# Head 3's sample-state units of an mLSTM layer: run between the steps of the output projections instead of between its chunks

## The chip, the cores and the metric

One Trainium2 chip; the same program runs on its 8 cores with different data, and no core writes to another. The metric is device time in microseconds (us) of the slowest core. Five engines of a core appear below: TensorE (PE; its weight loads are shown apart as PEld), VectorE (DVE), ScalarE (ACT), GpSimd (POOL) and SyncE (SP). In this kernel the last two only issue transfers: POOL those that convert float32 to bfloat16 (all weights), SP the others.

## The reference

One layer with three gated branches (a pooling branch, an mLSTM with a matrix memory C, a cross-attention), whose sum goes through one output projection. There are 4 prompt sequences of 2048 tokens and 128 sample sequences of 8 new tokens. The change touches the mLSTM of the samples and the phase that merges the branches. Per head (4 heads, width 512) and per sequence:

```python
def mlstm_chunk_step(carry, inp):
    C0, n0, m0 = carry
    ...
    s = jnp.einsum('bhtd,bhsd->bhts', q, k) * dw
    num = jnp.einsum('bhts,bhsd->bhtd', s, v) + inter_w[..., None] * jnp.einsum('bhvk,bhtk->bhtv', C0, q)
    den = jnp.sum(s, axis=-1) + inter_w * jnp.einsum('bhk,bhtk->bht', n0, q)
    h = num / jnp.maximum(jnp.abs(den), jnp.exp(-m))[..., None]
    ...
    C_new = decay[..., None, None] * C0 + jnp.einsum('bhs,bhsv,bhsk->bhvk', w, v, k)
...
yb = (jax.nn.sigmoid(o) * hb.astype(dt) * jax.nn.silu(z)) @ w_br_mlstm
merged = jax.nn.sigmoid(ga) * ya + jax.nn.sigmoid(gb) * yb + jax.nn.sigmoid(gc) * yc
y = x + rmsnorm(merged @ w_out, g_post)
```

## The kernel before

A core has 1024 prompt tokens (8 tiles of 128 rows) and 16 sample sequences of 8 tokens (tile 8), so 9 row tiles (`NT`). The normalised input `hT` stays in SBUF. The phases, in order: normalisation, memory keys, pooling branch, cross-attention, then the four mLSTM heads, then the merge of the branches, then the output projection.

**One head (lines 898 to 1065).** Eight prefix chunks, then five projections (k, v, q, o, z) of 9 steps each (a step is one row tile: 16 matmuls that accumulate in one PSUM bank, and one evacuation into `R3`), then the chunk loop of line 1001 over the 8 prompt tiles. A chunk is a chain that goes to and fro between TensorE, ScalarE and VectorE. Then the head's state is transposed (`identf`, line 1050) and stored (`Cp`).

**The sample part of a head (`make_sample`, line 791)** is made of `pre` (transposes of q and k, three small loads of which VectorE needs one, and the load of the first state), 16 units and `post` (normaliser, transpose, store to `yin`). Unit j handles sample sequence j: SP loads 1 MB of state `sC` into one of two float32 buffers `f8`; ScalarE casts it; TensorE makes 16 transposes in groups of 4, each group copied out by ScalarE; 4 matmuls add into bank 7; 4 more matmuls make the update, which VectorE adds into the `f8` buffer; SP stores that buffer to `Cs` (1 MB). The load of state j+1 is issued at the start of unit j, and it waits until the store of unit j-1 has ended, since it reuses that buffer.

Units of heads 0 to 2 are put in a list `pending` at the end of their head, and `hook` (line 893) takes one from it after every third projection step of the next head. Head 3 has no next head: its `pre` is placed ahead of its own chunk loop (line 996), two units follow each chunk (line 1038) and `post` follows the loop (line 1045). There the samples' q, k, v and gates are read from `R3`, tile 9.

**The merge (lines 1077 to 1112)** runs for 4 column blocks `db` and in each for 3 branches `bidx` (pooling, mLSTM, attention). A branch loads two weights (POOL, `load_w`), and has 9 steps. In a step SP loads the branch's input tile `yin` (256 KB for branches 0 and 2, 512 KB for branch 1) into one of six bfloat16 buffers `b4`; TensorE makes 16 gate matmuls (`hT` by `W[sg]`); ScalarE applies the sigmoid; TensorE makes 8 or 16 branch matmuls (`yin` by `W[sw]`), and VectorE multiplies and adds. Four weight buffers serve in turn: W0, W1, a part of `R3` and `arena`. Branch 1 reads from `yin` tile 8 what head 3's `post` has stored.

**What sets the order.** There is no scheduler: every engine executes its instructions in the order in which the code records them, and SP and POOL issue their transfers in that order. An instruction whose data or buffer isn't ready holds back everything behind it on its engine. `b4` and `f8` buffers are handed out in turn (`alloc_b`, six; `alloc_f`, two), so a step that takes three buffers and a unit that takes four decide together how early the next `yin` load finds a free one. All recorded operations show line 52 in the profile.

Of the kernel before, what the change touches and what calls it, by code (L numbers as in the profile page):

```python
# [9 lines left out]
ALU = mybir.AluOpType  # L10
# [211 lines left out]
def build():  # L222
# [32 lines left out]
    with ExitStack() as es:  # L255
        P = Prog(nc, es)
# [5 lines left out]
        R3 = sb("R3", [128, 4, NT + 1, 512], BF16)  # L262
# [27 lines left out]
        wj = sb("wj", [128, 16], F32)  # L290
# [60 lines left out]
        try:  # L351
# [106 lines left out]
            def r3k(slot, i):  # L458
                return ("R3", slot, i)
# [330 lines left out]

            def make_sample(h):
                si_ = 8 + (h % 2)
                ch = 16
                stt = {}

                def issue_c0(j_):
# [4 lines left out]
                def pre():  # L801
                    bank = 4 + rr("q", 2)
                    transposes(bank, [R3[:, 0, si_, c * 128:(c + 1) * 128] for c in range(4)] + [R3[:, 1, si_, c * 128:(c + 1) * 128] for c in range(4)],
                               identb, reads=[r3k(0, si_), r3k(1, si_), "identb"])
# [7 lines left out]
                    P.c("dve", lambda e: e.tensor_scalar(out=kp_s[:], in0=R3[:, 1, si_, :], scalar1=wall[:, ch, h:h + 1], scalar2=None, op0=ALU.mult),  # L812
                        reads=[r3k(1, si_), "wall"], writes=["kp_s"])
# [5 lines left out]
                    P.c("dve", lambda e: e.scalar_tensor_tensor(out=b4[bj][:, 0:512], in0=R3[:, 0, si_, :], scalar=dall[:, ch, h:h + 1],  # L819
                                                                in1=n0e, op0=ALU.mult, op1=ALU.mult, accum_out=rr_s[:, 2:3]),  # L820
                        reads=[r3k(0, si_), "dall", "f8_%d" % fe], writes=["b4_%d" % bj, "rrs2"])
                    stt["nxt"] = issue_c0(0)

                def unit(j):
# [21 lines left out]
                    def fnum(e):  # L846
                        ins = None
                        if j == 0:
                            e.matmul(ps[7][:], lhsT=PT_s[:], rhs=R3[:, 2, si_, :], start=True, stop=False)
# [4 lines left out]
                    P.c("pe", fnum, reads=["PT_s", r3k(2, si_), "b4_%d" % bm] + [("b4c", bct, kc) for kc in range(4)], writes=["ps7"])  # L854
# [3 lines left out]
                    P.c("dve", lambda e: e.tensor_scalar(out=b4[bkj][:, 0:512], in0=R3[:, 1, si_, :], scalar1=wj[:, 0:1], scalar2=None,  # L858
                                                         op0=ALU.mult), reads=[r3k(1, si_), "wj"], writes=["b4_%d" % bkj])
                    for vc in range(4):  # L860
                        bank = rr("p", 4)
                        mm_group(bank, [R3[:, 2, si_, vc * 128:(vc + 1) * 128]], [b4[bkj][:, 0:512]], 512, reads=[r3k(2, si_), "b4_%d" % bkj])
# [7 lines left out]
                def post():  # L870
# [14 lines left out]
                    P.c("dve", lambda e: e.scalar_tensor_tensor(out=b4[by][:, 0:512], in0=ps[7][:], scalar=rr_s[:, 1:2],  # L885
                                                                in1=R3[:, 3, si_, :], op0=ALU.mult, op1=ALU.mult),
                        reads=["ps7", "rrs1", r3k(3, si_)], writes=[("b4q", by, 0)])
                    to_featmajor([b4[by][:, c * 128:(c + 1) * 128] for c in range(4)], [("b4q", by, 0)], 4, 8 + h * 4, 8)
# [9 lines left out]
            for h in range(4):  # L898
# [95 lines left out]
                if h > 0:  # L994
                    posts[h - 1]()
                if h == 3:
                    pre_, unit_, post_ = make_sample(h)
                    pre_()
                    for j_ in range(16):
                        pending.append(lambda j_=j_, unit_=unit_: unit_(j_))  # L1000
                for i in range(8):
# [35 lines left out]
                    state_update(ch, kp, ["kp"], R3[:, 2, i, :], [r3k(2, i)], i == 7)  # L1037
                    if h == 3:
                        for _ in range(2):
                            if pending:  # L1040
                                pending.pop(0)()
                if h == 3:
                    while pending:
                        pending.pop(0)()
                    post_()
                _ck("F%dm" % h)
# [13 lines left out]
                if h < 3:  # L1060
                    pre_, unit_, post_ = make_sample(h)
                    pre_()
                    posts[h] = post_
                    for j_ in range(16):
                        pending.append(lambda j_=j_, unit_=unit_: unit_(j_))

# [10 lines left out]
            for db in range(4):  # L1077
                for bidx, (wsrc, kc0, nk, gname) in enumerate(br):
                    sw = load_w(wsrc, 0, nk, db * 512, 512)
                    sg = load_w(w_in, 0, KC, OFF[gname] + db * 512, 512)  # L1080
                    for i in range(NT):
                        bi = alloc_b()
                        yt = b4[bi]
# [170 lines left out]
```

How the kernel before makes its waits and increments, by code:

```python
        def run(e, eng):  # L155
            waited = {}
            for op in prog.ops[e]:
                ws = []
                if op.pre is not None:
                    ws.append(op.pre)
                for dd in op.deps:
                    ws.append(dd.ev)
                best = {}
                for (s, v) in ws:
                    k = id(s)
                    if v > best.get(k, (None, 0))[1]:
                        best[k] = (s, v)
                for k, (s, v) in best.items():
                    if waited.get(k, 0) < v:
                        eng.wait_ge(s, v)
                        waited[k] = v
                if op.fn is None:
                    continue
                ins = op.fn(eng)
                if op.kind == "d":
                    ins.then_inc(op.ev[0], 16)
                elif op.ev is not None:
                    ins.then_inc(op.ev[0], 1)
```

## Time and profile before

| | us |
|---|---|
| runs of the kernel before | 4015.32 and 4238.47, median 4126.89 |
| the profiled execution, device time | 4034.66 |
| its span on the slowest core (core 6) | 4033.1 |
| spans of cores 0 to 3 | 3919.8 to 3945.8 |
| spans of cores 4 to 7 | 4024.9 to 4033.1 |
| PE, DVE, ACT busy | 2774.5, 940.6, 861.4 |

Times in the rows below are us from the start of the span unless marked ns. In a row of the timeline come start, duration, engine, the operation with its output and input names (buffer numbers left out), the count of instructions merged in the row, and in square brackets how long the engine was idle before and what ended that. SPq and POOL rows with DMA_DIRECT2D are issues of transfers, not the transfers. `s_f` is an `f8` buffer, `s_b` a `b4` buffer, `ps` a PSUM bank.

### The profile page before, as it was taken

The page shows a single profiled execution, that of the slowest core. Times are in us where ns is not written, and L with a number is a line of the kernel's source. Part 1 is how long each engine was busy: PE and PEld are TensorE (multiplying, and loading weights), DVE is VectorE, ACT ScalarE, POOL GpSimd, SP SyncE. Part 2 cuts the span into 40 slices and gives each one's busy share as a digit, 9 for nine tenths or more (in the row PEclk, how much of TensorE's full clock was granted, in tenths as well). Part 3 has the DMA queues.
Part 4 walks back from the last instruction along what each step waited for, and adds up shares of the span by engine and source line. Part 5 has one row for each costly group of instructions (what it writes and reads, how often), then busy time and mean ns, then how long its engine had stood idle before and what let it go on. Part 6 is the DMA issues. An engine that isn't in the chain of part 4 may idle for free.

```text
span 4033.1 us, 38204 instructions; the slowest of 8 cores (3919.8 to 4033.1 us)
## 1 busy us (share of the span) xinstructions
PE 2774.5 (69%) x13830; PEld 1338.7 (33%) x13830; DVE 940.6 (23%) x1635; ACT 861.4 (21%) x1191; POOL 95.0 (2%) x105
## 2 busy tenths in 40 slices
PE   1544787443389668875688747887446989898848
PEld 1322343222234233332333323333223434343413
DVE  2100111443311221313213231222342111121213
ACT  2111211222110212233122321323342010101111
POOL 0000000000000000000000000000000000000000
PEclk9977878555599678886789868888667989898969
DMA  7544421143614313652137512464446655647274
GB/s 168 108 91 97 78 52 24 26 76 63 112 42 63 49 62 85 157 140 63 65 101 158 141 43 79 105 167 116 144 162 147 120 106 110 114 100 125 66 160 168
DMA packets 245686, 408.65 MB, mean 101 GB/s; under 512 B 12504, under 2 KB 138088, under 8 KB 240238
## 3 DMA queue, kind: packets, MB, share of 16 engines
q0 software_dynamic: 128464, 136.60, 25.3%
q1 hardware_dynamic: 117038, 269.61, 20.2%
q8 instruction: 114, 1.87, 0.2%
q14 instruction: 70, 0.57, 0.0%
HBM read 440.86 MB, written 102.37 MB: 135 GB/s over the span
## 4 chain that ended last, share of the span: by engine, by line
PE 61%; DMA 11%; ACT 10%; DVE 9%; issue 7%; DVEq 0%; SPq 0%; ACTq 0%; another core or an unknown queue 0%; POOL 0%; POOLq 0%
PE ps L52 61%; ACT s_b L52 8%; DMA s_b<-yin 3%; DVE s_b L52 3%; DVE s_gbc L52 2%; DVE s_mx L52 2%; DMA s_b<-hps 1%; DMA s_W<-w_out 1%; DMA s_W<-w_in 1%; DVE s_f L52 1%; ACT s_qkT L52 1%; DMA pools<-s_f 1%; DMA Cp<-s_f 1%; DMA Cs<-s_f 0%; DMA s_W<-w_kv 0%
## 5 line engine op out<-in xcount | busy, mean ns | idle before, releaser
L52 PE MATMUL ps<-s_W,s_hT 128*128 128x512 bf16 x4896 | 1106.4, 387 | 4.1 <-DVE s_nst L52 2.5
L52 PE MATMUL ps<-s_identb,s_b 128*128 128x128 bf16 x2136 | 248.4, 279 | 658.6 <-DVE s_b L52 444.0
L52 PEld LDWEIGHTS ps<-s_W,s_hT 128*128 128x128 bf16 x4896 | 486.8, 100 | 617.8 <-issue 72.4
L52 PE MATMUL ps<-s_W,s_b 128*128 128x512 bf16 x1920 | 456.6, 395 | 179.5 <-DMA s_b<-hps 55.7
L52 PEld LDWEIGHTS ps<-s_identb,s_b 128*128 128x128 bf16 x2136 | 185.1, 125 | 735.7 <-issue 728.5
L52 PEld LDWEIGHTS ps<-s_W,s_b 128*128 128x128 bf16 x1920 | 190.5, 101 | 421.4 <-issue 220.4
L52 ACT ACTIVATE s_b<-ps 128x512 bf16<-128x512 f32 x180 | 107.5, 597 | 897.2 <-PE ps L52 897.2
L52 DVE SCALAR_TENSOR_TENSOR s_f<-s_f,s_dsall,ps 128x512 f32<-128x512 f32 x256 | 174.3, 743 | 510.0 <-PE ps L52 506.9
L52 PE MATMUL ps<-s_b,s_b 128*128 128x512 bf16 (+1 forms) x512 | 165.1, 470 | 104.5 <-ACT s_b L52 103.5
L52 PE MATMUL ps<-s_R,s_b 128*128 128x512 bf16 x864 | 203.0, 388 | 22.6 <-DMA s_b<-yin 22.6
L52 ACT ACTIVATE s_b<-ps,s_dsall 128x512 bf16<-128x512 bf16 x256 | 162.1, 683 | 249.3 <-PE ps L52 247.7
L52 PE MATMUL ps<-s_arena,s_hT 128*128 128x512 bf16 x864 | 201.2, 387 | 0.0
L52 ACT COPY s_b<-ps 128x512 bf16<-128x512 bf16 (+1 forms) x122 | 92.7, 760 | 333.2 <-PE ps L52 325.7
L52 ACT ACTIVATE s_R<-ps 128x512 bf16<-128x512 f32 x108 | 64.4, 596 | 351.6 <-PE ps L52 351.5
L52 DVE TENSOR_TENSOR s_b<-ps,s_b 128x512 f32<-128x512 f32 x72 | 49.8, 692 | 367.5 <-PE ps L52 367.5
L52 ACT CAST s_b<-s_f 128x2048 bf16<-128x2048 f32 x64 | 120.9, 1889 | 41.4 <-DMA s_f<-sC 33.1
L52 PEld LDWEIGHTS ps<-s_R,s_b 128*128 128x128 bf16 x864 | 85.4, 99 | 129.9 <-issue 32.1
L52 DVE CAST s_R<-ps 128x512 bf16<-128x512 f32 x81 | 56.0, 692 | 281.6 <-PE ps L52 281.6
L52 PEld LDWEIGHTS ps<-s_arena,s_hT 128*128 128x128 bf16 x864 | 86.1, 100 | 106.6 <-issue 8.9
L52 PE MATMUL ps<-s_b,s_R 128*128 128x512 bf16 x256 | 111.5, 584 | 0.0
L52 PEld LDWEIGHTS ps<-s_b,s_b 128*128 128x128 bf16 x512 | 52.2, 116 | 177.0 <-issue 157.3
L52 DVE SCALAR_TENSOR_TENSOR s_gbc<-s_gbc,s_dall,ps 128x512 f32<-128x512 f32 x128 | 95.7, 748 | 57.3 <-PE ps L52 44.5
(192 smaller groups left out, 1684.6 us busy)
## 6 DMA issues: line engine op xcount, KB each, us to landing
s_W<-w_in POOLq DMA_DIRECT2D x34, 2048.0 KB, 24.1
s_f<-sC SPq DMA_DIRECT2D x64, 1024.0 KB
Cs<-s_f SPq DMA_DIRECT2D x64, 1024.0 KB
s_b<-hps SPq DMA_DIRECT2D x42, 512.0 KB
s_f<-xm SPq DMA_DIRECT2D x18, 1024.0 KB
s_b<-yin SPq DMA_DIRECT2D x72, 256.0 KB
s_b<-yin SPq DMA_DIRECT2D x36, 512.0 KB
s_arena<-w_in POOLq DMA_DIRECT2D x6, 2048.0 KB, 33.2
```

The costliest lines, as they stand in the source:

```text
L52: ins = getattr(eng, name)(*a, **k)
```

## The change

`make_sample` takes a source argument. For head 3 the four sample tiles (q, k, v, gates) are copied at the end of the head from `R3` to `Cb`, a buffer that the chunk loop no longer needs, and `pre`, the units and `post` read them there. `pre` now follows the chunk loop, and head 3's 16 units go into `pending` as the other heads' do. In the merge each step of the first column block takes one unit ahead of itself: 9 in branch 0, 7 in branch 1; ahead of branch 1's last step comes `post`.

```diff
-                if h == 3:
-                    pre_, unit_, post_ = make_sample(h)
-                    pre_()
-                    for j_ in range(16):
-                        pending.append(lambda j_=j_, unit_=unit_: unit_(j_))
                 for i in range(8):
...
-                    if h == 3:
-                        for _ in range(2):
-                            if pending:
-                                pending.pop(0)()
-                if h == 3:
-                    while pending:
-                        pending.pop(0)()
-                    post_()
...
                 if h < 3:
                     pre_, unit_, post_ = make_sample(h)
-                    pre_()
-                    posts[h] = post_
-                    for j_ in range(16):
-                        pending.append(lambda j_=j_, unit_=unit_: unit_(j_))
+                else:
+                    for s_ in range(4):
+                        if s_ % 2 == 0:
+                            P.c("act", lambda e: e.copy(out=Cb[:, s_, :], in_=R3[:, s_, 9, :]), reads=[r3k(s_, 9)], writes=[("SQ", s_), "Cb"])
+                        else:
+                            P.c("dve", lambda e: e.tensor_copy(out=Cb[:, s_, :], in_=R3[:, s_, 9, :]), reads=[r3k(s_, 9)], writes=[("SQ", s_), "Cb"])
+                    pre_, unit_, post_ = make_sample(h, src=Cb)
+                pre_()
+                posts[h] = post_
+                for j_ in range(16):
+                    pending.append(lambda j_=j_, unit_=unit_: unit_(j_))
...
                     for i in range(NT):
+                        if db == 0 and bidx == 1 and i == 8:
+                            while pending:
+                                pending.pop(0)()
+                            posts[3]()
+                        elif pending:
+                            pending.pop(0)()
                         bi = alloc_b()
```

SP's order at the start of the merge, before: the `Cp` stores of head 3 and then one `yin` load after the other (buffers 0, 2, 4 in turn).

```order
L52 DMA Cp<-s_f_0 128x512
L52 DMA np_<-s_nout 4x128
L52 DMA s_b_0<-yin 128x1024
L52 DMA s_b_2<-yin 128x1024
L52 DMA s_b_4<-yin 128x1024
L52 DMA s_b_0<-yin 128x1024
```

And with the change:

```order
L52 DMA s_f_0<-sC 128x4x512
L52 DMA Cs<-s_f_1 128x4x512
L52 DMA s_b_4<-yin 128x1024
L52 DMA s_f_1<-sC 128x4x512
L52 DMA Cs<-s_f_0 128x4x512
L52 DMA s_b_4<-yin 128x1024
```

Each `yin` load now stands right behind a unit's 1 MB store, and in branch 0 all of them use the same buffer, number 4.

TensorE's order in the merge, before (branch 0 and the first step of branch 1):

```order
L52 MATMUL ps<-s_W,s_hT 128x512 x16
L52 MATMUL ps<-s_W,s_b_4 128x512 x8
L52 MATMUL ps<-s_arena,s_hT 128x512 x16
L52 MATMUL ps<-s_R,s_b_0 128x512 x16
```

With the change, the last step of branch 0 and the first of branch 1:

```order
L52 MATMUL ps<-s_identb,s_b_0 128x128 x16
L52 MATMUL ps<-s_b_1,s_b_2 128x512 x4
L52 MATMUL ps<-s_b_3,s_Cb 128x512 x4
L52 MATMUL ps<-s_W,s_hT 128x512 x16
L52 MATMUL ps<-s_W,s_b_4 128x512 x8
L52 MATMUL ps<-s_identb,s_b_0 128x128 x16
L52 MATMUL ps<-s_b_1,s_b_2 128x512 x4
L52 MATMUL ps<-s_b_3,s_Cb 128x512 x4
L52 MATMUL ps<-s_arena,s_hT 128x512 x16
L52 MATMUL ps<-s_R,s_b_4 128x512 x16
```

A unit's 24 small pieces of work (16 transposes, 4 and 4 matmuls) stand ahead of each step's 16 gate matmuls, and the 8 or 16 branch matmuls end it.

## Rows read from the trace of the kernel before

**Rows 1.** The page: busy time by engine, and the chain that ended last.
```profile
PE 2774.5 (69%) x13830; PEld 1338.7 (33%) x13830; DVE 940.6 (23%) x1635; ACT 861.4 (21%) x1191; POOL 95.0 (2%) x105
PE 61%; DMA 11%; ACT 10%; DVE 9%; issue 7%; DVEq 0%; SPq 0%; ACTq 0%; another core or an unknown queue 0%; POOL 0%; POOLq 0%
```

**Rows 2.** Stretches: length, busy by engine (count), PE's granted clock, DMA share, GB/s.
```profile
2324.36:2437.07 112.71, 50.96 (x278) 26.45 (x279) 42.08 (x88) 29.44 (x40) 0.00 (x0) 0.62 0.12 34
2819.27:3064.82 245.55, 121.56 (x682) 62.32 (x682) 101.56 (x209) 100.90 (x122) 0.00 (x0) 0.64 0.47 154
3086.88:3205.66 118.78, 118.10 (x537) 52.92 (x538) 20.07 (x29) 11.34 (x19) 4.02 (x4) 0.98 0.56 111
```

**Rows 3.** Timeline after head 2's chunks: the first state load, then the small load's arrival.
```profile
2444.90 0.43 SPq L52 DMA_DIRECT2D s_f<-sC  x1
...
2450.23 0.75 DVE L52 SCALAR_TENSOR_TENSOR s_b<-s_R,s_dall,s_f 128x512 bf16<-128x512 bf16 x1 [5.34 <-DMA s_f<-sn]
```

**Rows 4.** Timeline in head 3's last stretch: post, state transposes, weights, first merge step.
```profile
3060.21 0.44 PE L52 MATMUL ps<-s_kp_s,s_rowmb 128*16 128x512 bf16 x1
...
3064.44 0.59 PE L52 MATMUL ps<-s_identb,s_b 128*128 128x128 bf16 x4 [3.68 <-DVE s_b L52]
3064.82 3.07 PE L52 MATMUL ps<-s_identf,s_gbc 128*128 128x128 f32 x16
3065.00 1.14 POOL L52 DMA_DIRECT2D s_R<-wbm  x1 [259.06 <-DVE s_b L52]
...
3086.88 3.57 PE L52 MATMUL ps<-s_W,s_b 128*128 128x512 bf16 x8 [15.43 <-DMA s_b<-yin]
```

**Rows 5.** Timeline in head 1's q projection: one unit on TensorE, then projection matmuls.
```profile
1650.26 0.61 PE L52 MATMUL ps<-s_identb,s_b 128*128 128x128 bf16 x8
...
1656.43 11.03 PE L52 MATMUL ps<-s_W,s_hT 128*128 128x512 bf16 x48
```

**Rows 6.** Timeline in head 1's z projection: a unit's end, its store, the next unit.
```profile
1786.20 1.87 PE L52 MATMUL ps<-s_b,s_b 128*128 128x512 bf16 x4 [0.93 <-ACT s_b L52]
...
1789.57 11.04 PE L52 MATMUL ps<-s_W,s_hT 128*128 128x512 bf16 x48
...
1791.39 0.38 SPq L52 DMA_DIRECT2D Cs<-s_f  x1
...
1795.71 0.37 SPq L52 DMA_DIRECT2D s_f<-sC  x1
...
1801.25 1.89 ACT L52 CAST s_b<-s_f 128x2048 bf16<-128x2048 f32 x1
...
1803.28 0.61 PE L52 MATMUL ps<-s_identb,s_b 128*128 128x128 bf16 x8 [2.68 <-ACT s_b L52]
...
1806.69 0.59 PE L52 MATMUL ps<-s_b,s_b 128*128 128x512 bf16 x1 [0.93 <-ACT s_b L52]
```

**Rows 7.** DMA rate in 40 slices of 0.3 us from 1790 to 1802.
```profile
GB/s 0 0 0 0 0 0 0 116 362 403 389 396 369 382 362 403 307 62 0 0 0 0 61 225 89 198 341 382 389 423 410 403 369 184 21 0 0 0 0 0
```

**Rows 8.** Issues by POOL and SP while a weight load runs (issued at 1651.08).
```profile
1651.08 1.14 POOL L52 DMA_DIRECT2D s_W<-w_in  x1 [53.60 <-PE ps L52]
...
1658.25 0.38 SPq L52 DMA_DIRECT2D Cs<-s_f  x1
1669.70 0.37 SPq L52 DMA_DIRECT2D s_f<-sC  x1
```

**Rows 9.** Issues in the merge's first 220 us: KB each, median us to landing.
```profile
s_W<-w_in POOLq DMA_DIRECT2D x2, 2048.0 KB, 36.3
```

**Rows 10.** Timeline: one branch-0 step of the merge on TensorE.
```profile
3095.84 3.62 PE L52 MATMUL ps<-s_W,s_hT 128*128 128x512 bf16 x16
...
3099.29 1.89 PE L52 MATMUL ps<-s_W,s_b 128*128 128x512 bf16 x8
```

**Rows 11.** Chain in the merge: start, length, what.
```profile
3139.25 10.70 DMA s_b<-yin
...
3205.70 12.12 DMA s_b<-yin
```

More of the change, by code:

```diff
@@ L789, in build, with make_sample @@
             posts = {}
-            def make_sample(h):
+            def make_sample(h, src=None):
                 si_ = 8 + (h % 2)
@@ L794, in make_sample @@
                 stt = {}
+                if src is None:
+                    SQ = lambda s_: R3[:, s_, si_, :]
+                    sqk = lambda s_: r3k(s_, si_)
+                else:
+                    SQ = lambda s_: src[:, s_, :]
+                    sqk = lambda s_: ("SQ", s_)
                 def issue_c0(j_):
@@ L802, in pre @@
                     bank = 4 + rr("q", 2)
-                    transposes(bank, [R3[:, 0, si_, c * 128:(c + 1) * 128] for c in range(4)] + [R3[:, 1, si_, c * 128:(c + 1) * 128] for c in range(4)],
-                               identb, reads=[r3k(0, si_), r3k(1, si_), "identb"])
+                    transposes(bank, [SQ(0)[:, c * 128:(c + 1) * 128] for c in range(4)] + [SQ(1)[:, c * 128:(c + 1) * 128] for c in range(4)],
+                               identb, reads=[sqk(0), sqk(1), "identb"])
                     P.c("act", lambda e: e.copy(out=qk_s[:, 0:1024], in_=psb[bank][:, 0:1024]), reads=["ps%d" % bank], writes=["qk_s"])
@@ L811, in pre @@
                         reads=["ps%d" % bank, "wall", "ub"], writes=["PT_s"])
-                    P.c("dve", lambda e: e.tensor_scalar(out=kp_s[:], in0=R3[:, 1, si_, :], scalar1=wall[:, ch, h:h + 1], scalar2=None, op0=ALU.mult),
-                        reads=[r3k(1, si_), "wall"], writes=["kp_s"])
+                    P.c("dve", lambda e: e.tensor_scalar(out=kp_s[:], in0=SQ(1), scalar1=wall[:, ch, h:h + 1], scalar2=None, op0=ALU.mult),
+                        reads=[sqk(1), "wall"], writes=["kp_s"])
                     ld("sp", n0[:], sn[:, h, :], ["n0"])
@@ L818, in pre @@
                     bj = alloc_b()
-                    P.c("dve", lambda e: e.scalar_tensor_tensor(out=b4[bj][:, 0:512], in0=R3[:, 0, si_, :], scalar=dall[:, ch, h:h + 1],
+                    P.c("dve", lambda e: e.scalar_tensor_tensor(out=b4[bj][:, 0:512], in0=SQ(0), scalar=dall[:, ch, h:h + 1],
                                                                 in1=n0e, op0=ALU.mult, op1=ALU.mult, accum_out=rr_s[:, 2:3]),
-                        reads=[r3k(0, si_), "dall", "f8_%d" % fe], writes=["b4_%d" % bj, "rrs2"])
+                        reads=[sqk(0), "dall", "f8_%d" % fe], writes=["b4_%d" % bj, "rrs2"])
                     stt["nxt"] = issue_c0(0)
@@ L848, in fnum @@
                         if j == 0:
-                            e.matmul(ps[7][:], lhsT=PT_s[:], rhs=R3[:, 2, si_, :], start=True, stop=False)
+                            e.matmul(ps[7][:], lhsT=PT_s[:], rhs=SQ(2), start=True, stop=False)
                         for c in range(4):
@@ L853, in fnum @@
                         return ins
-                    P.c("pe", fnum, reads=["PT_s", r3k(2, si_), "b4_%d" % bm] + [("b4c", bct, kc) for kc in range(4)], writes=["ps7"])
+                    P.c("pe", fnum, reads=["PT_s", sqk(2), "b4_%d" % bm] + [("b4c", bct, kc) for kc in range(4)], writes=["ps7"])
                     P.c("dve", lambda e: e.tensor_tensor(out=wj[:, 0:1], in0=wall[:, ch, h:h + 1], in1=rowm[:, j:j + 1], op=ALU.mult),
@@ L857, in unit @@
                     bkj = alloc_b()
-                    P.c("dve", lambda e: e.tensor_scalar(out=b4[bkj][:, 0:512], in0=R3[:, 1, si_, :], scalar1=wj[:, 0:1], scalar2=None,
-                                                         op0=ALU.mult), reads=[r3k(1, si_), "wj"], writes=["b4_%d" % bkj])
+                    P.c("dve", lambda e: e.tensor_scalar(out=b4[bkj][:, 0:512], in0=SQ(1), scalar1=wj[:, 0:1], scalar2=None,
+                                                         op0=ALU.mult), reads=[sqk(1), "wj"], writes=["b4_%d" % bkj])
                     for vc in range(4):
                         bank = rr("p", 4)
-                        mm_group(bank, [R3[:, 2, si_, vc * 128:(vc + 1) * 128]], [b4[bkj][:, 0:512]], 512, reads=[r3k(2, si_), "b4_%d" % bkj])
+                        mm_group(bank, [SQ(2)[:, vc * 128:(vc + 1) * 128]], [b4[bkj][:, 0:512]], 512, reads=[sqk(2), "b4_%d" % bkj])
                         P.c("dve", lambda e: e.scalar_tensor_tensor(
@@ L885, in post @@
                     P.c("dve", lambda e: e.scalar_tensor_tensor(out=b4[by][:, 0:512], in0=ps[7][:], scalar=rr_s[:, 1:2],
-                                                                in1=R3[:, 3, si_, :], op0=ALU.mult, op1=ALU.mult),
-                        reads=["ps7", "rrs1", r3k(3, si_)], writes=[("b4q", by, 0)])
+                                                                in1=SQ(3), op0=ALU.mult, op1=ALU.mult),
+                        reads=["ps7", "rrs1", sqk(3)], writes=[("b4q", by, 0)])
                     to_featmajor([b4[by][:, c * 128:(c + 1) * 128] for c in range(4)], [("b4q", by, 0)], 4, 8 + h * 4, 8)
@@ L1061, in build @@
                     pre_, unit_, post_ = make_sample(h)
-                    pre_()
-                    posts[h] = post_
-                    for j_ in range(16):
-                        pending.append(lambda j_=j_, unit_=unit_: unit_(j_))
+                else:
+                    for s_ in range(4):
+                        if s_ % 2 == 0:
+                            P.c("act", lambda e: e.copy(out=Cb[:, s_, :], in_=R3[:, s_, 9, :]), reads=[r3k(s_, 9)], writes=[("SQ", s_), "Cb"])
+                        else:
+                            P.c("dve", lambda e: e.tensor_copy(out=Cb[:, s_, :], in_=R3[:, s_, 9, :]), reads=[r3k(s_, 9)], writes=[("SQ", s_), "Cb"])
[4 more added lines that the diff above has]
+                    pending.append(lambda j_=j_, unit_=unit_: unit_(j_))
             _ck("F")
```

## The prediction

> **What bounds the kernel now.** I read the page's busy shares and its chain first. TensorE is busy 69% of the span and carries 61% of the chain that ended last [rows 1], so an edit pays if it takes TensorE's idle time out of a stage, and costs if it puts idle time into a stage where TensorE had none. The table of stretches shows both kinds of stage. Head 3's chunk loop with its 16 units, from the last matmuls of head 2's part to the transposes of head 3's state, takes 245.55 us with TensorE busy 121.56 of them. The same stretch of head 2, chunks alone, takes 112.71 with 50.96 busy: a bare chain, in which three engines wait for each other. The merge's first 17 steps (from the first branch matmul to the end of the mLSTM branch) take 118.78 us, and TensorE is busy in 118.10 of them. The granted clock is 0.64, 0.62 and 0.98 [rows 2]. So the work leaves a stage that is half idle, at a low clock, and enters one that is full.
>
> **What is removed.** The chunk loop of head 3 should fall to head 2's length: 245.55 - 112.71 = 132.8 us saved [rows 2]. (Both stretches hold one `post`; after the change head 2's `post` is still there, and head 3's has moved.)
>
> **The head of the merge.** Before, the first branch matmul comes 3086.88 - 3064.82 = 22 us after the state transposes, and its last wait, 15.43 us, is for the `yin` load [rows 4]. With the change the copies to `Cb`, `pre` and unit 0 stand between. In head 2 `pre` follows the state transposes directly: its state load is issued 2444.90 - 2437.07 = 7.8 us after them [rows 2, 3]. The weights for branch 1 (to `R3` and `arena`) become free to load at about that moment, as they did at 3065.00 [rows 4], so the state load runs beside a weight load. The trace has the price of 1 MB in that case: a store issued at 1658.25 holds the next load until 1669.70, 11.4 us; without a weight load the same takes 1795.71 - 1791.39 = 4.3 [rows 6, 8]. So the state is there 7.8 + 11.4 = 19 us after the transposes; cast 1.9, unit 6.8 (below): 28. Then the gate matmuls start, the unit's store is issued 1.8 later, takes 11.4, and the `yin` load behind it about 2.5 (a quarter of 1 MB): 28 + 16 = 44 us. Against 22 before: +22.
>
> **One unit on TensorE.** From its first transposes to the first projection matmul: 1656.43 - 1650.26 = 6.2 us [rows 5]. Where the clock is low, 1806.69 - 1803.28 = 3.4 to the first of the 8 matmuls and 1789.57 - 1786.20 = 3.4 for those 8: 6.8 [rows 6]. I take 6.8, because a step will now contain a wait.
>
> **The wait in each step.** This is the term that decides. After the unit, TensorE goes on with 16 gate matmuls, 3099.29 - 3095.84 = 3.45 us [rows 10], and then needs `yin`. Before, up to three `yin` loads were under way ahead of their steps. Now the load of step i stands in SP's queue behind the store of unit i. That store is issued 1791.39 - 1789.57 = 1.8 us after the gate matmuls start, since it waits for VectorE's last addition, and it is over 4.3 us later [rows 6]. The 0.3 us slices show 1 MB moving in about 2.9 us at 380 to 400 GB/s [rows 7]; at that rate 256 KB behind it need 0.7 us and 512 KB 1.35. With 0.3 for the second issue `yin` is there 1.8 + 4.3 + 0.3 + 0.7 = 7.1 us after the gate matmuls began, or 7.8 in branch 1. They cover 3.45, so TensorE stands still for some 4 us in every one of the 15 steps that follow. What hides the unit's DMA in the other heads is 48 projection matmuls, 11 us, with no load to wait for [rows 6]; here that cover is gone.
>
> That a later load waits for an earlier store is the one thing here that no row shows: both issues of a pair end late together. The Trainium skill ("DMA: Bandwidth & Descriptors", section on queues, rings and completion order) says that each DMA engine takes descriptors in ring order, and that SP owns one ring on each engine; by that rule the 7.1 stands. If instead both shared the engines evenly, `yin` would be there after about 5 us, the steps would be 2 to 3 us shorter and the sum some 35 us smaller. No run here shows which.
>
> **A step's length.** Branch 0: unit 6.8, 7.1 until `yin`, 8 branch matmuls. These take 8 x 0.216 = 1.7 us at the upper of the two levels (3.45 us for 16 [rows 10]) and 3.4 at the lower one (3.37 for 8 [rows 6]). After a wait of 4 us I take 2.6, the middle. Sum 16.5. Branch 1: 6.8 + 7.8 + 4.9 (16 matmuls, between 3.45 and 6.7) = 19.5. ScalarE's cast of the next state, 1.9 us, lies beside TensorE's wait, and the state itself is early: its load is issued about 6 us into a step and is used in the next but one.
>
> **Weight loads in flight.** A pair of 2 MB weights lands up to 36.3 us after its issue [rows 9]. The first pair covers the head of the merge and almost nothing after it (2 us). The next pair is issued when branch 0 ends and so lies over 1.5 steps of branch 1; each gets 11.4 - 4.3 = 7 us more for the store and some 3 for the load: +15.
>
> **The last two steps.** Step 7 of branch 1 has no unit left: 8 us. Ahead of step 8 comes `post`, 3064.44 - 3060.21 = 4.2 us to its transposes [rows 4]; then a copy, a store to `yin` (4.3 is 1 MB's; I take 2.5) and the load of the same data: about 12.5 us until it is there, and 3.45 for the branch matmuls: 16.
>
> **The sum.** From the first branch matmul to the end of branch 1: 8 x 16.5 + 2 + 7 x 19.5 + 15 + 8 + 16 = 309.5 us, where there were 118.8 [rows 2]: +190.7. With -132.8 and +22 that is +80 us. On the profiled execution's 4034.66 us: **4115 us**, 2.0% slower. The two runs shown are 4015.32 and 4238.47, so their median of 4126.89 is no better base than that execution, which lies 0.5% above the faster of them; 2%, about what a measurement of this kernel can tell from no change, is 81 us.
>
> The copies to `Cb` I cost at nothing: four of 128x512, two on ScalarE and two on VectorE, beside the 27 us that the state load and its store take at the head of the merge; uncovered they would be one or two us. The merge's later branches keep their order, so I leave them alone. The waits for `yin` at the seams of the branches (10.70 and 12.12 us [rows 11]) arise from a weight load issued just then, and the second of them stays.
>
> **Rivals.**
> (a) *`yin` is hidden after all, and the units cost only TensorE's own work.* For it: the gate matmuls run at the lower clock after a unit and last up to 6.7 us, which is almost the 7.1. Against it: if they are slow, the step is longer by as much. The floor of a step is 6.2 + 3.45 + 1.7 and 0.8 for the part of the cast that sticks out, 12.1; in branch 1 13.1. Sum 8 x 12.1 + 7 x 13.1 + 8 + 12 = 209, that is +90; with -132.8 and a head of the merge that costs only 15: -28 us, 4007. This is the case on the other side: not slower. It decides if `yin` lands within 4 us of the gate matmuls' start.
> (b) *The clock stays low through the 16 steps, and weight loads hurt more steps.* Branch matmuls 3.4 and 6.8: steps of 17.3 and 21.4, with 25 us for weight loads and 30 for the head of the merge: 8 x 17.3 + 2 + 7 x 21.4 + 25 + 24 = 339, so 339 - 118.8 - 132.8 + 30 = +117: 4152. For it: the chunk stages, broken up by waits, have a granted clock of 0.62 to 0.64 [rows 2]. Against it: a step holds 16 matmuls in a row. The Trainium skill ("TensorE: Matmul & The Clock Gate", part 1) says that the throttled state is the default and activity releases it, which leaves this open.
> (c) *Faster by over 2%.* From (a), the wait of 10.70 us at the first seam would have to go too, and 40 us more. I see no place for that.
> (d) *The change doesn't do what it says.* The order of instructions shows the move, so there is nothing here for it.
>
> **How the numbers follow.** The forecast mechanism (a `yin` wait of 2 to 5 us per step, +45 to +110) 0.55; (a) 0.2; (b) 0.22, up to +155; (c) 0.03. The range leaves out the lower half of (a) and the tail of (b): 4012 to 4185. Slower by over 2% (above +81) are 0.27 of the forecast's 0.55 and nearly all of (b): 0.48; faster 0.04; within 2%: 0.48. So the sign is what I am surer of (some 0.78 for slower at all), not that it passes 2%.
>
> **What would show it.** In the changed kernel: head 3's chunk loop at about 113 us with its `post`, some 14 a chunk; a repeating group in the merge's first 17 steps with TensorE idle 3 to 4 us, ended by the DMA of `yin`; a `Cs` issue 1.8 us after each block of gate matmuls and a `yin` issue 0.4 later; steps of 16 to 17 us in branch 0 and 19 to 20 in branch 1, some 27 beside weight loads; a granted clock of 0.7 to 0.85. Wrong if the steps are near 12 and 13 us, which is (a), if TensorE waits for ScalarE's cast rather than for `yin`, or if the loop of chunks does not shrink by 130.

## The result, and the profile after

| | before | after |
|---|---|---|
| median | 4033.41 us (10 runs) | 4128.18 us (11 runs) |
| lowest | 3963.59 us | 4088.74 us |
| profiled execution | 4034.66 us | 4099.15 us |

The changed kernel takes 1.0291 times the time of the kernel before (95% interval 1.0223 to 1.0359): slower. One of the two executions behind the median of 4126.89 us that stood ahead of the prediction fell in a state of the chip in which one die is slower, and the ratio leaves such executions out. Ten executions put the kernel before at 4033.41, next to the one on which the sum was made. The medians of the table are 94.8 us apart, the two profiled executions 64.5.

The page of the changed kernel answers [rows 1]: less of the chain is TensorE (59%), more is DMA (12%).

```profile
PE 2771.0 (68%) x13595; PEld 1342.2 (33%) x13830; DVE 941.0 (23%) x1637; ACT 861.7 (21%) x1193; POOL 95.0 (2%) x105
PE 59%; DMA 12%; DVE 10%; ACT 9%; issue 8%; SPq 1%; DVEq 0%; ACTq 0%; another core or an unknown queue 0%; POOL 0%; POOLq 0%
```

The table of stretches of the changed kernel (core 4, the slowest) answers [rows 2]; columns as there. The first stretch is head 3's chunk loop, the second the head of the merge, the third the merge's first 17 steps after their first gate matmuls, and the last reaches from head 2's `post` to the first store of the merged block. I call this last one **the stage**; it is the measure for all experiments below.

```profile
2803.20:2916.08 112.88, 48.94 (x272) 26.41 (x279) 42.07 (x88) 29.44 (x40) 0.00 (x0) 0.62 0.11 33
2916.08:2962.58 46.50, 15.37 (x69) 8.80 (x71) 6.28 (x14) 12.58 (x15) 2.28 (x2) 0.57 0.94 189
2962.58:3280.26 317.68, 197.06 (x838) 83.81 (x856) 71.29 (x135) 73.99 (x93) 2.01 (x2) 0.81 0.44 130
2803.20:3328.09 524.89, 308.16 (x1394) 140.36 (x1422) 132.94 (x257) 122.63 (x160) 6.80 (x7) 0.76 0.43 112
```

The same stage in the kernel before:

```profile
2819.27:3248.21 428.94, 284.22 (x1422) 136.50 (x1422) 132.41 (x255) 122.45 (x158) 6.77 (x7) 0.77 0.54 138
```

The chunk loop shrank from 245.55 to 112.88 us. The merge's first 17 steps became 317.68 us, of which TensorE is busy 197. The 118.78 us of [rows 2] are not the same stretch: in the kernel before, the attention branch, whose gate matmuls read `s_W`, begins at 3195.09, so that row runs two steps too far. The 17 steps take 108.21 us there:

```profile
3195.09 3.62 PE L52 MATMUL ps<-s_W,s_hT 128*128 128x512 bf16 x16
```

```profile
3086.88:3195.09 108.21, 107.53 (x488) 48.16 (x489) 17.30 (x25) 10.15 (x17) 2.01 (x2) 0.98 0.54 111
```

Over the stage the instructions are nearly the same (1422 weight loads in both); TensorE is busy 24 us longer for them, and the DMA share falls from 0.54 to 0.43. The stage differs from core to core: over the eight cores of each trace it takes 412.9 to 437.9 us before (median 424.9) and 519.3 to 532.1 after (median 521.6). So a difference of 10 or 20 us between single cores of two runs can be scatter, and the medians of eight cores stand in a table at the end of the experiments. What lies outside the stage has a median of 3558 us before and 3545 after, so these two traces show no loss there.

The timeline of one step of branch 0 shows where the time goes (start, duration, engine, operation, and what ended the idle time before it):

```profile
3065.78 3.57 PE L52 MATMUL ps<-s_W,s_b 128*128 128x512 bf16 x8 [4.24 <-DMA s_b<-yin]
3069.14 1.06 PE L52 MATMUL ps<-s_identb,s_b 128*128 128x128 bf16 x8
...
3072.80 1.02 PE L52 MATMUL ps<-s_b,s_b 128*128 128x512 bf16 x4 [1.01 <-ACT s_b L52]
...
3075.04 3.61 PE L52 MATMUL ps<-s_W,s_hT 128*128 128x512 bf16 x15 [0.36 <-DVE s_f L52]
3076.94 0.38 SPq L52 DMA_DIRECT2D Cs<-s_f  x1
3077.47 0.39 SPq L52 DMA_DIRECT2D s_b<-yin  x1
...
3081.86 0.37 SPq L52 DMA_DIRECT2D s_f<-sC  x1
...
3082.75 1.87 PE L52 MATMUL ps<-s_W,s_b 128*128 128x512 bf16 x4 [4.10 <-DMA s_b<-yin]
```

The branch matmuls stand 16.97 us apart. The store is issued 1.90 us after the gate matmuls begin, the `yin` load 0.53 later, and its data are there 7.7 us after that beginning, when TensorE has stood still for 4.10. The waits of TensorE for `yin` ahead of instructions between 3087 and 3205 before (first row), and between 2962 and 3280 after (second row), as total, times, longest:

```profile
PE ps L52 <- DMA s_b<-yin: 16.1, 2, 15.4
```

```profile
PE ps L52 <- DMA s_b<-yin: 98.3, 17, 16.0
```

In both rows one wait is that of the first branch matmul, at the head of the merge: 15.4 us before [rows 4], 14.4 after. The steps behind it waited 0.7 us in all before and 83.9 us in 16 waits after. That is most of what the stage lost.

On the changed kernel's chain the long waits are where two weights are loading: at the head of the merge and at the start of branch 1.

```profile
2946.11 16.12 DMA s_b<-yin
...
3112.48 17.04 DMA s_b<-yin
```

### The profile page after: what moved, and what is told of

The parts are those of the page before. It is cut to its first block, busy times and chain, and to the rows that moved or that the text cites. A ratio compares the mean times of both kernels' runs of the same rounds, so it can differ in the third digit from the quotient of the medians.

```text
span 4097.6 us, 38003 instructions; the slowest of 8 cores (4018.9 to 4097.6 us)
## 1 busy us (share of the span) xinstructions
PE 2771.0 (68%) x13595; PEld 1342.2 (33%) x13830; DVE 941.0 (23%) x1637; ACT 861.7 (21%) x1193; POOL 95.0 (2%) x105
## 4 chain that ended last, share of the span: by engine, by line
PE 59%; DMA 12%; DVE 10%; ACT 9%; issue 8%; SPq 1%; DVEq 0%; ACTq 0%; another core or an unknown queue 0%; POOL 0%; POOLq 0%
PE ps L52 59%; ACT s_b L52 8%; DMA s_b<-yin 5%; DVE s_b L52 3%; DVE s_gbc L52 2%; DVE s_mx L52 2%; DVE s_f L52 2%; DMA s_b<-hps 1%; DMA s_W<-w_out 1%; DMA s_W<-w_in 1%; ACT s_qkT L52 1%; DMA s_f<-xm 1%; SPq L52 1%; DMA s_wpg<-wpg 0%; DMA s_W<-w_kv 0%
## 5 line engine op out<-in xcount | busy, mean ns | idle before, releaser
L52 PE MATMUL ps<-s_R,s_b 128*128 128x512 bf16 x852 | 218.7, 410 | 66.4 <-DMA s_b<-yin 65.4
L52 PE MATMUL ps<-s_b,s_b 128*128 128x512 bf16 (+1 forms) x485 | 153.8, 461 | 112.3 <-ACT s_b L52 112.1
L52 PE MATMUL ps<-s_qkT 128*128 128x128 bf16 x128 | 18.5, 297 | 144.1 <-ACT s_qkT L52 144.1
```

Source lines behind the costliest of these rows:

```text
L52: ins = getattr(eng, name)(*a, **k)
```

## The experiments

**What the units cost where they stand.** `units_out` leaves head 3's 16 units out of the changed kernel, and with them the update and store of head 3's sample states and their share of the sample outputs.

```diff
-                for j_ in range(16):
+                for j_ in range(16 if h < 3 else 0):
                     pending.append(...)
```

> The changed kernel without head 3's 16 units (it leaves out the update and the store of head 3's sample states and their share of the sample outputs; pre and post stay). It prices the units where each kernel has them. The prediction's theory (steps lengthened by the unit and by a wait for yin, from 5.2 and 6.9 us to 17.1 and 20.2): the merge's first 17 steps return to about 120 us, some 200 less than in the changed kernel, the time is about 3905 us, 0.97 of the kernel before. The units then cost 6.8 us each in the chunk loop and 12 to 13 in the merge. Rival (something outside the merge was made slower by the move): the time stays above 0.985 of the kernel before.

Measured: 0.9619 of the kernel before (0.9516 to 0.9722), 3905.83 us. The stage (last matmuls of head 2 to the merge's first store) and its first part, the chunk loop:

```profile
2851.30:3146.86 295.56, 218.24 (x1037) 103.24 (x1037) 77.24 (x145) 53.45 (x80) 6.78 (x7) 0.81 0.41 87
2851.30:2964.04 112.74, 50.69 (x279) 26.43 (x279) 42.07 (x88) 29.51 (x40) 0.00 (x0) 0.59 0.08 28
```

So the stage without units takes 295.6 us, with them in the chunk loop 428.9, in the merge 524.9. A unit costs (428.9 - 295.6) / 16 = 8.3 us in the loop and (524.9 - 295.6) / 16 = 14.3 in the merge (8.2 and 14.2 by the medians of eight cores), where 6.8 and 12 to 13 were expected. The loss is in this stage, and nothing outside it was slowed down enough to keep the time above the rival's 0.985. The units were not free in the chunk loop either: each lengthened it by more than its own 6.8 us on TensorE, idle gaps or not. The merge charges 6 us more.

**Is it the wait for `yin`?** `yin_first` issues the load ahead of the step's unit.

```diff
+                        bi = alloc_b()
+                        yt = b4[bi]
+                        P.d("sp", ...yin...)
                         if pending:
                             pending.pop(0)()
-                        bi = alloc_b()
-                        yt = b4[bi]
-                        P.d("sp", ...yin...)
```

> The changed kernel with each yin load issued ahead of the step's unit and not behind it; nothing else moves. Theory of the wait behind the store: the wait of 4 to 5 us in 15 steps goes, steps of 12 to 13 us in branch 0 and 13 to 15 in branch 1 (17.1 and 20.2 now), some 65 to 75 us less in all: ratio to the kernel before 1.005 to 1.015. Rival (the step is as long as the units' own transfers of 2 MB need, or the low clock fills it): steps stay above 16 us, ratio above 1.022.

Measured: 1.0034 (0.997 to 1.0098). The stage, and three steps' first transposes:

```profile
2811.21:3261.99 450.78, 295.66 (x1422) 135.77 (x1422) 132.92 (x257) 122.99 (x160) 6.78 (x7) 0.78 0.51 130
```

```profile
3016.67 0.61 PE L52 MATMUL ps<-s_identb,s_b 128*128 128x128 bf16 x8 [0.90 <-ACT s_b L52]
...
3028.36 0.61 PE L52 MATMUL ps<-s_identb,s_b 128*128 128x128 bf16 x8 [0.90 <-ACT s_b L52]
...
3041.22 0.61 PE L52 MATMUL ps<-s_identb,s_b 128*128 128x128 bf16 x8 [0.90 <-ACT s_b L52]
```

Steps of branch 0 now take 11.69 and 12.86 us in turn, and the stage 74 us less than in the changed kernel (80 by the medians of eight cores): the wait for `yin` was most of the loss. The ratio is a little better than the 1.005 to 1.015 expected. The 0.90 us left are the end of ScalarE's cast. In the shorter step 11.69 - 5.2 = 6.5 us are one unit's own chain on TensorE, these 0.90 with it. The stage still takes 17 us more than in the kernel before (by the medians), and this kernel's chain shows a second term:

```profile
2951.53 19.09 DMA Cs<-s_f
2970.69 17.57 DMA s_f<-sC
...
3086.15 16.89 DMA Cs<-s_f
3103.11 14.23 DMA s_f<-sC
```

Both pairs lie beside a pair of weight loads (issued at 2932 and 3079).

**Does the load wait for the store's bytes?** `swap` issues both at the same moment in the other order; the load is made to wait for the same additions as the store.

```diff
-  store Cs(j); load yin (no wait for the additions)
+  load yin, reads=[... , ("f8c", fi, 0..3)]; store Cs(j)
```

> The changed kernel with the yin load and the unit's 1 MB store exchanged in SP's queue; the yin load waits for the same additions as the store, so it is issued at the same moment, now 0.4 us ahead of the store. If a later load waits behind the bytes of an earlier store (queue in order): yin is there 4 to 5 us after the gate matmuls start and not 7.5, the wait falls from 4.2 us to about 1.5, steps shorten by 2 to 3 us, 30 to 45 us in all: ratio 1.018 to 1.022. If the two share the DMA engines evenly and the yin load's time is its own latency: no change of the step beyond 0.7 us, ratio 1.026 to 1.029.

Measured: 1.0138 (1.0004 to 1.0271), stage 475.65 us, 49 less than the changed kernel. The ratio's interval holds both forecasts, so the stage has to tell them apart. Its timeline:

```profile
3096.06 4.51 PE L52 MATMUL ps<-s_W,s_hT 128*128 128x512 bf16 x16
3097.95 0.33 SPq L52 DMA_DIRECT2D s_b<-yin  x1
3098.33 0.54 SPq L52 DMA_DIRECT2D Cs<-s_f  x1
3101.69 1.89 PE L52 MATMUL ps<-s_W,s_b 128*128 128x512 bf16 x8 [1.12 <-DMA s_b<-yin]
...
3114.82 3.50 PE L52 MATMUL ps<-s_W,s_b 128*128 128x512 bf16 x8 [2.34 <-DMA s_b<-yin]
```

256 KB issued ahead of the store are there after 3.7 us, behind it after 5.3 (3077.47 to 3082.75), and they are issued 0.5 us earlier: 5.6 us after the gate matmuls began and not 7.7. So the load comes 2.1 us earlier, and the wait falls from 4.1 to between 1.1 and 2.3. The steps shorten by more, to 13.1 to 14.5 us from 16.97: after the shorter wait the 8 branch matmuls take 1.7 to 3.3 us where they took 3.4. That fits the 49 us of 16 steps. In the changed kernel `yin` did not overtake: the store was over at 3081.86 at the latest (the next `sC` load waits for it), the load 0.9 us later, though it has a quarter of the bytes. But this does not prove a strict queue: the load gains 1.5 us in flight, half of the 2.9 us in which 1 MB moves [rows 7], and 5.6 us lies between the 4 to 5 expected of a strict queue and the 7 or more of no effect. The rest of the wait is the late issue and the load's own 3.7 us, which `yin_first` takes out.

**Can a unit overlap with the step at all?** `interleave` is `yin_first` with the gate matmuls in four groups between and behind the unit's groups of transposes.

```diff
                     for kc in range(4):
                         transposes(...); P.c("act", ...copy out...)
+                        if gate is not None and kc > 0:
+                            gate(kc - 1)
+                    if gate is not None:
+                        gate(3)
```

> yin_first, and the 16 gate matmuls of a step split into four groups that stand between and behind the unit's four groups of transposes, so that TensorE has work while ScalarE copies a group out. Theory (a unit's 6.2 to 6.8 us on TensorE contain some 3 us of waiting for ScalarE, in the chunk loop as in the merge, and that is why moving it whole wins nothing): steps of 9.5 to 11 us in branch 0 and 10.5 to 12 in branch 1, 30 to 45 us less than yin_first; ratio to the kernel before 0.99 to 1.0. Rival (the two state buffers bound the step: load, cast, unit, store in turn): steps stay at 12 or more, no gain over yin_first.

Measured: 0.9977 (0.9893 to 1.006), stage 439.87 us: 11 less than `yin_first`, not 30 to 45. The trace fits the rival: in a stretch without weight loads the next cast waits for its state, whose load was issued only when the store before had ended.

```profile
3049.25 0.38 SPq L52 DMA_DIRECT2D Cs<-s_f  x1
...
3051.82 1.90 ACT L52 CAST s_b<-s_f 128x2048 bf16<-128x2048 f32 x1 [5.87 <-DMA s_f<-sC]
...
3053.86 1.01 PE L52 MATMUL ps<-s_identb,s_b 128*128 128x128 bf16 x8 [4.63 <-ACT s_b L52]
...
3055.96 0.37 SPq L52 DMA_DIRECT2D s_f<-sC  x1
```

The next load goes out 6.7 us after the store, into the buffer that the store has emptied.

**More time per transfer.** `spread` does the mLSTM branch last in the first column block and takes units in two of three steps; `spread_interleave` adds the interleaving, `spread_early` the early load of one weight in the chunk loop.

```diff
-                for bidx, (...) in enumerate(br):
+                for bidx, (...) in enumerate([br[0], br[2], br[1]] if db == 0 else br):
...
+                        if pending and (bidx * NT + i) % 3 != 2:
+                            pending.pop(0)()
```

> The changed kernel with the mLSTM branch done last in the first column block, the units taken in two of three of the 26 steps before its last one, and each yin load issued ahead of the step's unit. Units stay whole on TensorE. Theory: each unit still costs its 6.5 us chain; what is won over yin_first is that the store, load and weight transfers get half as much time again, so the waits of 17 to 19 us for states beside the weight loads (four in yin_first) shrink: 15 to 30 us less than yin_first, ratio to the kernel before 0.995 to 1.0. Rival (transfers were not what held the steps): no gain, ratio 1.003 or more.

> spread, and the unit's transposes interleaved with the step's gate matmuls as in interleave. If the pause between a store and the next load beside weight loads was all that hid the gain of interleaving, the unit's TensorE time falls to about 4 us: 35 us less than interleave, ratio to the kernel before 0.985 to 0.99. If the unit's chain through ScalarE and VectorE bounds the step even so: within 10 us of interleave, ratio 0.996.

> spread_interleave, and one of the two weights of the merge's second branch (the gate weights, whose buffer is free) is loaded during head 3's chunk loop, where the DMA engines are nearly idle. Theory (the head of the merge, 46 us from the state transposes to the first branch matmul, and the first steps wait for transfers that share the engines with two weights of 2 MB): 5 to 15 us less than spread_interleave. Rival (one weight alone is enough to keep the engines full during the head): 0 to 4 us.

Measured: `spread` 1.0089 (1.0043 to 1.0135), stage 455.07 us; no gain over `yin_first`, so the rival's forecast. `spread_interleave` and `spread_early` have no ratio; the stage of the former took 443.18 us in its trace, within 10 us of `interleave`, as its second alternative said. Its waits for `yin` between 2985 and 3320, and one of them, show why more room did not help: the load of a step without a unit stands right behind the last unit's store, and only 16 gate matmuls cover it.

```profile
PE ps L52 <- DMA s_b<-yin: 57.6, 13, 8.7
```

```profile
3063.37 0.38 SPq L52 DMA_DIRECT2D Cs<-s_f  x1
...
3063.90 1.46 SPq L52 DMA_DIRECT2D s_b<-yin  x2
...
3070.49 3.16 PE L52 MATMUL ps<-s_W,s_b 128*128 128x512 bf16 x8 [3.69 <-DMA s_b<-yin]
```

What the early weight is worth stays open.

**A third state buffer.** In the merge `gbc`, 8 KB a partition, holds nothing. `yin_first_3buf` and `interleave_3buf` use it as a third buffer and load each state two units ahead.

```diff
+                    f8.append(gbc); NFV[0] = 3
...
-                    stt["nxt"] = issue_c0(0)
+                    stt["nxt"] = [issue_c0(0), issue_c0(1)]
```

> yin_first with a third 1 MB state buffer for head 3's units (gbc, 8 KB a partition, which holds nothing in the merge) and each state loaded two units ahead. Theory (beside weight loads a store takes 11 to 19 us and the next state's load waits for it, since there are two buffers): the waits for Cs and sC, about 50 us on yin_first's chain, fall to 20 to 30; plain steps stay at 11.7 us; ratio to the kernel before 0.995 to 1.0. Rival (the DMA engines themselves are full then, buffers don't matter): ratio 1.003 as yin_first.

> interleave with the same third state buffer and states loaded two units ahead. Theory (interleave's plain steps of 14 to 16 us are bound by the two state buffers: store 4.7 to 6.2, load 6, cast 1.9, then the unit): steps fall to 9 to 11 us in branch 0 and 11 to 12 in branch 1, 45 to 60 us less than interleave; ratio to the kernel before 0.982 to 0.987. Rival (ScalarE's and VectorE's chain or the DMA rate bounds the step): within 10 us of yin_first_3buf.

Measured: 1.0009 (0.9965 to 1.0053) and 0.9974 (0.9932 to 1.0016); stages, in this order:

```profile
2813.80:3243.72 429.92, 293.25 (x1422) 134.83 (x1422) 132.88 (x257) 122.67 (x160) 6.77 (x7) 0.80 0.55 137
```

```profile
2852.94:3282.75 429.81, 277.31 (x1394) 132.50 (x1422) 132.88 (x257) 125.93 (x160) 6.78 (x7) 0.79 0.57 138
```

The buffer took 21 and 10 us off the stage (13 and 14 by the medians of eight cores), and both are level with the kernel before. The first ends just above its forecast of 0.995 to 1.0, the second well short of its 0.982 to 0.987. On the second's chain three of the four long waits beside weight loads are for `yin` now, which again goes out behind a store:

```profile
2997.98 17.83 DMA s_b<-yin
3019.48 17.70 DMA s_b<-yin
3116.98 19.23 DMA Cs<-s_f
3138.80 17.58 DMA s_b<-yin
```

**The `yin` load ahead of the store.** `ahead` is `interleave_3buf` with each `yin` load issued a step ahead, in front of the current unit's store; `wpg` becomes a seventh `b4` buffer and the sigmoids get buffers of their own. `before_ahead` gives the kernel before the same buffers and loads in the merge, its units staying in the chunk loop.

```diff
+            b4.append(wpg[:].rearrange("p a b -> p (a b)"))
+            bsb = [kp[:], qk[:, 0:512]]
...
+                    if pf is not None:
+                        pf()    # next step's yin load
                     outs.append(P.d("sp", ...store Cs(j)...))
```

> interleave_3buf with each yin load issued one step ahead, in front of the current unit's store; for that the merge gets a seventh bfloat16 buffer (wpg) and two of their own for the sigmoids (kp, a part of qkT). Theory (what is left of the loss in interleave_3buf are four waits of 17 to 19 us beside the weight loads, where yin still stands behind a 1 MB store): these waits fall to under 10 us each, 25 to 45 us less than interleave_3buf, ratio to the kernel before 0.982 to 0.99; the column blocks without units may win some us more from deeper prefetch. Rival (beside weight loads the DMA engines are the bound and the waits only move to the states): ratio 0.994 or more.

> The kernel before (units in the chunk loop), with the same seven buffers and yin loads ahead in the merge and nothing else. It tells how much of a gain of the run ahead comes from the merge alone. Theory (the waits of 10 to 18 us for yin at the seams of the branches come from the buffers' turn as well as from the weight load): 4 to 8 us at each of some 8 seams, ratio 0.985 to 0.992. Rival (the seam's wait is the weight load's share of the DMA engines, whatever is issued when): ratio above 0.996.

> The same program as ahead, in more rounds, since three of its four executions were disturbed. The stage from head 2's post to the merge's first store took 412 us in ahead's trace, 426 in before_ahead's and 429 in the kernel's before. If the units in the merge, with all waits taken away, are worth these 14 us beyond before_ahead's ratio of 0.993: 0.988 to 0.991. If the gain is that of the merge's buffers alone: 0.992 to 0.996.

Measured: `before_ahead` 0.9928 (0.9883 to 0.9973). `ahead` has no ratio from its first rounds; repeated, it takes 0.9866 (0.9813 to 0.9919). The stages of `ahead` and of `before_ahead`:

```profile
2820.37:3232.60 412.23, 274.58 (x1426) 132.00 (x1426) 133.46 (x257) 126.42 (x162) 8.49 (x8) 0.80 0.55 144
```

```profile
2800.57:3226.49 425.92, 284.17 (x1422) 137.38 (x1422) 132.51 (x255) 122.40 (x158) 6.78 (x7) 0.76 0.54 139
```

A unit now costs (412.2 - 295.6) / 16 = 7.3 us in the merge, against 14.3 as the change made it and 8.3 in the chunk loop. (No run without units has the new buffers, so a little of the 7.3 may be theirs.) The chain of `ahead` still holds three long waits beside weight loads, which were to fall under 10 us: 22.07 and 17.04 us for `yin`, 24.55 for a store.

The medians of the stage over eight cores, in us:

| run | stage | run | stage |
|---|---|---|---|
| kernel before | 424.9 | changed kernel | 521.6 |
| `units_out` | 294.4 | `swap` | 476.0 |
| `yin_first` | 441.8 | `yin_first_3buf` | 428.6 |
| `interleave` | 432.8 | `interleave_3buf` | 418.6 |
| `spread` | 451.7 | `spread_interleave` | 435.3 |
| `before_ahead` | 422.6 | `ahead`, `ahead_again` | 412.2, 411.3 |

The merge's buffers alone are worth 0.7%, a little less than the 0.8 to 1.5% expected of them. That the moved units beat the unmoved ones is not shown in time, since the intervals of the two ratios overlap. In the stage the median is 10 us lower (0.3%), and seven of eight cores of `ahead_again` and all of `ahead` lie below every core of `before_ahead`.

## Why the prediction was right or wrong

**Chunk loop.** -132.8 forecast; 245.55 - 112.88 = -132.7. Right.

**Head of the merge.** 44 us forecast, 46.50 measured. Right but for 2.5 us, by its steps: the state load beside the weight load, then the store and `yin` behind it (16.12 us on the chain).

**One unit, and a step.** Forecast 16.5 and 19.5; measured 16.97, and in branch 1 20.17 (branch matmuls at 3188.78 and 3208.95). The three parts of a step were off by more than their sum:

| us | forecast | measured, branch 0 | forecast | measured, branch 1 |
|---|---|---|---|---|
| unit | 6.8 | 5.9 | 6.8 | 5.5 |
| gate matmuls' start to `yin` | 7.1 | 7.7 | 7.8 | 8.4 |
| branch matmuls | 2.6 | 3.4 | 4.9 | 6.2 |

The `yin` data come later because the store takes up to 4.9 us from its issue and not 4.3 (the next `sC` load, which waits for it, goes out then), and the load ends 0.9 after it. The branch matmuls come out of a wait of 4 to 5 us at the lower of the two clock levels (a granted clock of 0.50, and 0.55 in branch 1), where the text took the middle:

```profile
3065.78:3069.14 3.36, 3.36 (x8) 1.17 (x9) 0.00 (x0) 0.00 (x0) 0.00 (x0) 0.50 0.88 305
3188.78:3195.02 6.24, 6.24 (x16) 2.22 (x17) 0.00 (x0) 0.00 (x0) 0.00 (x0) 0.55 0.45 159
```

The mean clock over the 17 steps is 0.81, within the 0.7 to 0.85 named.

**Weight loads.** Forecast 15 us over one and a half steps of branch 1. The first branch matmul of branch 1 took nearly all of it: its wait was 15.95 where a plain one of branch 1 is about 5. Right within a few us.

**The last two steps.** Forecast 8 + 16 = 24 us; measured 7.0 and 19.1 (from 3254.14 to 3280.26), and the 17 steps as a whole are 8 us above the 309.5 of the sum. `post`'s matmuls, its store, the load of the same data and the last branch matmuls:

```profile
3261.14 0.38 PE L52 MATMUL ps<-s_kp_s,s_rowmb 128*16 128x512 bf16 x1
...
3266.63 0.33 SPq L52 DMA_DIRECT2D yin<-s_b  x1
3269.41 47.67 SPq L52 DMA_DIRECT2D s_b<-yin  x10
...
3275.12 1.52 PE L52 MATMUL ps<-s_R,s_b 128*128 128x512 bf16 x6 [4.11 <-DMA s_b<-yin]
```

**The sum.** Forecast +80. One term of it was misread: the 118.8 us for the same 17 steps before the change. They take 108.2, as shown in the section on the result, so the prediction's own terms give 309.5 - 108.2 - 132.8 + 22 = +90.5, that is 4125 us, 2.2%. Measured from `post` to the end of branch 1, the changed kernel takes 3280.26 - 2803.20 = 477.1 us on core 4. The kernel before takes 3195.09 - 2819.27 = 375.8 on core 6: +101.2. On core 4 it takes 382.73, with a wait for `yin` of 6.1 us where core 6 has 0.7, and the difference is +94.3:

```profile
2797.57:3180.30 382.73, 238.64 (x1179) 117.15 (x1203) 119.24 (x235) 115.94 (x146) 4.30 (x4) 0.73 0.53 140
```

Of the 21 us between +80 and +101, 10.6 are the misread term, 8.2 the 17 steps and 2.5 the head. Behind the end of branch 1 one wait went the other way. The second seam's wait for `yin` (12.12 us on the chain [rows 11], TensorE idle for 3.8 of them) was to stay. Four of the eight cores wait for `yin` in the attention branch before, and none after. So the whole stage lost 524.89 - 428.94 = 96.0 us, and 96.7 by the medians of eight cores: 2.4% of 4034. In time the change is +2.9% by the ratio, 117 us on 4033, with the stage's share just inside the interval, and 94.8 us by the medians of the table. The 0.5% between stage and ratio is shown nowhere in the traces and may be scatter.

**What went wrong.** The mechanism stands: a `yin` load behind each unit's store, and TensorE idle for 4 to 5 us in each step. What failed is the sizing. First, the cost of the first 17 steps before the change was put at 118.8 us and measures 108.2, because the stretch was read two steps past the end of the mLSTM branch. Second, the steps with units were put at 16.5 and 19.5 us and measure 16.97 and 20.17, mostly because the branch matmuls run at the lower clock right after the wait. Both errors took from the loss, so the sum ended on the 2% line, and the text gave "within 2%" and "slower by over 2%" 0.48 each. With both put right it lies at 2.5%. The number itself, 4115 against a measured 4128.18, is near. Against the median shown, 4126.89, it even reads as slightly faster; the text calls that median no base, rightly, as ten executions put it at 4033.41.

**The rivals.** (a), `yin` hidden, did not happen. `yin_first` shows that its floor was well placed (11.7 to 12.9 us where the text had 12.1), but also that its time was too low: 1.003, not 0.993, because waits of 14 to 19 us beside weight loads remain when `yin` is out of the way, and the 118.8 is in it too (with 108.2 it says 0.996). (b), a clock that stays low, happened in part: its 3.4 and 6.8 us for the branch matmuls are near the 3.4 and 6.2 measured, but the unit and the gate matmuls ran at a higher clock (16 gate matmuls in 3.6 us), and the mean is 0.81. The text treated "a later load waits for an earlier store" as the one thing that no row shows; `swap` puts 2.1 us a step on it. The Trainium skill ("DMA: Bandwidth & Descriptors", section on queues, rings and completion order) says that each DMA engine consumes descriptors in ring order. The traces agree in direction: the load issued behind the store ended behind it. In size they agree only by half. By that rule a load behind a store should take some 2.4 us longer in flight (an estimate: the 2.9 us of [rows 7] less the 0.5 by which the store was issued first), and it took 1.5 us longer.

## What to carry to other kernels

Before moving work from a stage with gaps into a full one, subtract: price the work in both places by leaving it out once. Here the units cost 8.3 us each where they were and 14.3 where they went, and neither place hid them. Take the stretch before and the stretch after between the same two instructions, and check it by the count: 8 + 8 x 24 + 9 x 32 = 488 matmuls are the 17 steps, and the row that the sum used has 537. When code is moved onto a queue, look at what its stores stand in front of: a small load that a step needs at once belongs ahead of a large store that nobody waits for, and the buffers' turn must let it go out that early. With loads ahead of stores, a third buffer and the unit's transposes between matmuls, the same move took 0.987 of the time instead of 1.029; half of the gain over the kernel before (0.993) comes from the merge's new buffers without any move.

## What the runs showed of the hardware

Beside a pair of 2 MB converting weight loads, 1 MB transfers of the other queue held up the chain for 14 to 19 us (19.09, 17.57, 16.89, 14.23 in `yin_first`; up to 24.55 in `ahead`), and 4.3 without them [rows 6]. The prediction had 11.4, from the case of a single weight load [rows 8]. A 256 KB load took 3.7 us from its issue to the matmul that needs it with a store issued right behind it (`swap`), and 5.3 with the store right ahead (the changed kernel). Right after a wait of 4.2 us, 8 matmuls of 128x512 took 3.36 us at a granted clock of 0.50, where the kernel before takes 1.73 for the same 8 without a wait (3094.11 to 3095.84), at a granted clock of 1.00.
